# A two-layer hybrid mixer: the order of the retention decay tables, the tokens' squares and the turned modulation rows in the opening

### Which function is being tuned?

```python
silu_c = jax.nn.silu(c)
silu_cc = jax.nn.silu(c_ctx)[None, :]
mod_l = (silu_c @ w_mod[layer] + b_mod[layer])[:, None, :]      # (1, 1, 6144)
mod_c = (silu_cc @ w_mod[layer] + b_mod[layer])[:, None, :]
sh1_l, sc1_l, g1_l, sh2_l, sc2_l, g2_l = jnp.split(mod_l, 6, axis=-1)
h_l = rms_norm(x, g_norm1[layer]) * (1.0 + sc1_l) + sh1_l       # x: 256 latent tokens x 1024
h_c = rms_norm(ctx, g_norm1[layer]) * (1.0 + sc1_c) + sh1_c     # ctx: 256 context tokens x 1024
...
pl = split_cols(h_lat @ w_in)                                   # first use of h
...
log_g = jax.nn.log_sigmoid(ret_decay)                           # (2, 4) of each layer
decay_in = jnp.where(mask[None], jnp.exp(log_gamma[:, None, None] * jnp.where(mask, rel, 0.0)[None]), 0.0)
q_dec = jnp.exp(log_gamma[:, None] * (idx + 1.0 - shift)[None, :])
k_dec = jnp.exp(log_gamma[:, None] * (BLOCK - 1.0 - idx)[None, :])
```

### What was edited?

On ScalarE the loop over the squares of x moves behind the decay exponentials. On VectorE the loop that copies the transposed x moves behind the decay tables and the columns taken from them. On TensorE the spread of 1/rms for the first normalisation is issued ahead of the transposes of the first modulation rows; the later call of `norm` stays for layer 1 alone. No operation is added or removed.

```diff
--- before.py
+++ after.py
@@ -674,7 +674,6 @@
                 pe.wait_ge(mod_landed[k], 16)
                 last = mod_multiply(psB, 2, k, modfirst[k])
             last.then_inc(mod_used, 1)
-            turn_rows(0, 0, psB[:, 3])
 
             def norm(k, T):
 
@@ -682,6 +681,9 @@
                 for b in range(T // P):
                     last = mm(psB[:, 1, b * P:(b + 1) * P], stat[:, 0, b:b + 1].broadcast_to([P, P]), ident[:])
                 last.then_inc(rinv_spread, 1)
+
+            norm(0, TOK)
+            turn_rows(0, 0, psB[:, 3])
 
             def h_arrived(k, c):
                 pe.wait_ge(h_split, k * KC + c + 1)
@@ -914,7 +916,7 @@
                 T = blocks_of(l) * P
                 if l:
                     mean_square(2 * l, KC - 1, 1, TOK, False, True)
-                norm(2 * l, TOK)
+                    norm(2 * l, TOK)
 
                 for u in range(MIX_UNITS):
                     s, blocks = u % 2, mix_blocks(l, u)
@@ -1257,10 +1259,6 @@
                 x = xT[:, c, 0:T] if isinstance(c, int) else xT[:, ds(c, 1), 0:T].rearrange("p o n -> p (o n)")
                 f(sqr[:, slot, 0:T], x, ACT.Square).then_inc(squares, 1)
 
-            for c in range(KC):
-                act.wait_ge(x_placed, c + 1)
-                square(0, c, c % 2, TOK, c < 2)
-
             act.wait_ge(lg_ready, 1)
             step(f(lgx[:, 1, :], lgx[:, 1, :], ACT.Exp, scale=-1.0))
             f(lgx[:, 1, :], lgx[:, 1, :], ACT.Ln, bias=1.0).then_inc(lg_steps, 1)
@@ -1278,6 +1276,10 @@
                         col = (l * 2 + d) * NH + hd
                         last = f(tmp[:, n % 2, d * P:(d + 1) * P], rel[:, d, :], ACT.Exp, scale=lgx[:, 2, col:col + 1])
                     last.then_inc(decay_exp, 1)
+
+            for c in range(KC):
+                act.wait_ge(x_placed, c + 1)
+                square(0, c, c % 2, TOK, c < 2)
 
             def root(k, ap):
                 act.wait_ge(ms_ready, k // ROOTS * (ROOTS - 2) + k % ROOTS)
@@ -1595,9 +1597,6 @@
                 step(V.tensor_scalar(gsc[:, l, second], mod[:, l, SC2 if second else SC1], 1.0, None, ALU.add))
                 step(tt(gsc[:, l, second], gsc[:, l, second], w, ALU.mult))
 
-            for c in range(KC):
-                dve.wait_ge(x_turned, c + 1)
-                V.tensor_copy(xT[:, c, :], psA[:, c % 4, :]).then_inc(x_placed, 1)
             dve.wait_ge(lg_landed, loaded(lg_landed))
             step(V.tensor_scalar(lgx[:, 1, :], lgx[:, 0, :], -1.0, None, ALU.mult))
             tt(lgx[:, 1, :], lgx[:, 0, :], lgx[:, 1, :], ALU.max).then_inc(lg_ready, 1)
@@ -1620,6 +1619,9 @@
                 for l in range(DEPTH):
                     step(V.tensor_copy(cdec[rows, l], expcol[rows, 3, l].rearrange("p d (c a) -> p d c a", a=2)[:, :, :, a]))
 
+            for c in range(KC):
+                dve.wait_ge(x_turned, c + 1)
+                V.tensor_copy(xT[:, c, :], psA[:, c % 4, :]).then_inc(x_placed, 1)
             def norm(k, T):
                 l, second = divmod(k, 2)
                 nb = T // P
```

### What does the profiler show before the change?

The page is one execution under the profiler, slowest core; times in us unless marked ns, Lnnn a source line. Parts: engine busy times, 40 slices in busy tenths (PEclk is TensorE's granted clock), DMA queues, the critical chain, the costliest instruction groups (busy, mean ns, idle before and its releaser), DMA issues.

```text
span 1778.4 us, 25983 instructions
## 1 busy us (share of the span) xinstructions
PE 1695.4 (95%) x9746; PEld 1458.5 (82%) x9746; DVE 1149.0 (65%) x1478; ACT 836.6 (47%) x1101; POOL 23.1 (1%) x46
## 2 busy tenths in 40 slices
PE   5999899999999999999989899997999999999998
PEld 3888678888877887888879779996888888888887
DVE  3646446344425773476456666654898988898886
ACT  4423544222225332222343454334777777777774
POOL 0000000000000000000000000000000000000000
PEclk9899999999999999999989999996999999999999
DMA  8555203333224663486234305544898998998994
GB/s 311 204 213 178 84 1 95 95 95 95 95 71 121 195 184 90 116 290 206 76 105 133 99 16 165 166 136 139 303 362 320 352 340 318 350 338 321 348 334 167
DMA packets 209205, 339.17 MB, mean 191 GB/s; under 512 B 13760, under 2 KB 152536, under 8 KB 202976
## 3 DMA queue, kind: packets, MB, share of 16 engines
q1 hardware_dynamic: 201424, 295.24, 48.6%
q0 software_dynamic: 5920, 42.47, 6.5%
q10 hardware_dynamic: 1776, 0.27, 0.1%
HBM read 336.89 MB, written 1.05 MB: 190 GB/s over the span
## 4 chain that ended last, share of the span: by engine, by line
PE 92%; DVE 4%; ACT 3%; issue 1%; DMA 0%; SPq 0%; DVEq 0%; ACTq 0%
PE psA L612 69%; PE psB L612 19%; PE psB L749 1%; DVE wlo L1545 1%; ACT whi L1231 1%; PE psA L1092 1%; ACT L1231 1%; DVE tmp L1545 1%; PE psB L1069 0%; DMA xrows<-ctx 0%; PE psA L670 0%; DVE hf L1645 0%; ACT expT L1231 0%; PE psB L703 0%; DVE mix L1545 0%
## 5 line engine op out<-in xcount | busy, mean ns | idle before, releaser
L1231 ACT ACTIVATE whi<-raw 128x1024 fp32r<-128x1024 f32 x212 | 212.9, 1052 | 603.7 <-PE psA L612 552.5
L1545 DVE TENSOR_TENSOR wlo<-raw,whi 128x1024 fp32r<-128x1024 f32 x212 | 250.0, 1222 | 308.7 <-ACT whi L1231 307.9
L1545 DVE TENSOR_TENSOR elo<-eraw,ehi 128x896 fp32r<-128x896 f32 (+2 forms) x384 | 396.0, 1086 | 52.9 <-ACT ehi L1231 52.3
L1231 ACT ACTIVATE ehi<-eraw 128x896 fp32r<-128x896 f32 (+2 forms) x384 | 342.5, 945 | 120.3 <-PE psA L612 67.7
L612 PE MATMUL psA<-hhi,whi 128*128 128x512 f32 (+1 forms) x864 | 311.1, 360 | 4.9 <-DVE hlo L1659 2.9
L612 PE MATMUL psA<-hlo,whi 128*128 128x512 f32 (+1 forms) x864 | 310.0, 359 | 0.0
L612 PE MATMUL psA<-hhi,wlo 128*128 128x512 f32 (+1 forms) x864 | 309.8, 359 | 0.0
L612 PE MATMUL psA<-ehi,ghi 128*128 128x512 f32 (+1 forms) x512 | 188.2, 368 | 2.4 <-issue 2.4
L612 PE MATMUL psA<-elo,ghi 128*128 128x512 f32 (+1 forms) x512 | 188.5, 368 | 0.0
L612 PEld LDWEIGHTS psA<-hhi,whi 128*128 128x128 f32 x864 | 163.8, 190 | 29.9 <-issue 3.2
L612 PE MATMUL psA<-ehi,glo 128*128 128x512 f32 (+1 forms) x512 | 188.1, 367 | 0.0
(11 more groups left out here) (265 smaller groups left out, 2477.3 us busy)
## 6 DMA issues: line engine op xcount, KB each, us to landing
eraw<-moe_w SPq DMA_DIRECT2D x256, 448.0 KB, 5.1
raw<-w_in SPq DMA_DIRECT2D x104, 512.0 KB, 4.6
eraw<-moe_w SPq DMA_DIRECT2D x96, 512.0 KB, 5.5
raw<-ffn_w SPq DMA_DIRECT2D x60, 512.0 KB, 4.2
modffn<-w_mod POOLq DMA_DIRECT2D x24, 1024.0 KB, 5.1
modmix<-w_mod POOLq DMA_DIRECT2D x16, 1024.0 KB, 6.4
modfirst<-w_mod SPq DMA_DIRECT2D x8, 1024.0 KB, 16.7
raw<-w_branch SPq DMA_DIRECT2D x16, 512.0 KB, 4.5
```

The source lines that it names most:

```text
L1231: return nc.scalar.activation(out, in_, func, **k)
L1545: return V.tensor_tensor(out, a, b, op)
```

### What were the times without the change?

| what | value |
|---|---|
| median of 3 runs (1779.21 to 1785.35) | 1779.22 us |
| the profiled execution, its own time | 1780.29 us |
| its span | 1778.4 us |
| TensorE busy in the span | 95% |
| issue of the load of ctx, and its landing | 5.50 us, 8.0 us later |
| issue of the load of `rel` (two issues of 0.47 us earlier), to landing | 3.7 us |
| VectorE's 8 copies of x | 14.83 to 20.8 us, 0.66 us each from the fourth on |
| first matmul of the first projection unit | 51.15 us |

### Did it help?

The kernel needs nearly the same time, 0.33% more.

The changed kernel takes 1788.64 us (median of 13 runs, 1776.24 to 1791.27) against 1780.43 us for the kernel before (median of 13 runs, 1779.21 to 1785.35); the ratio is 1.0033, 95% interval 1.0018 to 1.0048. 1777.0 us was forecast, with 1779.9 us as the upper end. The profiled execution of the changed kernel took 1790.55 us, its span 1788.7 us, at a mean granted clock of 0.966. Five of the 13 runs (1790.55 to 1791.27 us) show that clock or 0.965; two were much shorter, 1776.24 and 1777.62 us at 0.977 and 0.975. The trace is that of one of the longer runs.

The account below looks back on a forecast made before the run. The prediction took a chain across engines, not TensorE at its peak, to bound the opening. Products ending at 42.3 us and an unchanged 3.65 us put the first scaled chunk 2.3 us earlier, giving 1777.0 us, range 1774.5 to 1779.9.

Parts of the forecast that it names:

- The decay work: Decay work on ScalarE and VectorE, put ahead of x: starts at 8.7 us, ends at about 20.8.
- The stretch from the copied rows to the first scaled chunk: Set by VectorE's low parts of the weights: unchanged at 3.65 us, first scaled chunk at about 46.0 against 48.28.
- the decay work would no longer be waited for: After the last modulation product: the decay work, until 44.50 us before, leaves its place as the last wait.
- the order of the spread and the turned rows: Before the first scaled chunk: root and spread are done beside the copy of the rows, leaving 3.65 us unchanged.
- The end of the last transpose: Transposes of x on TensorE: copies of x begin about 6 us later, last transpose ends at about 25.4, not 19.76.
- the 2.3 us that the first scaled chunk would come earlier: End of the opening: first scaled chunk at about 46.0 us against 48.28, 2.3 us earlier.
- a start of the products at half clock: Mean squares and modulation products after TensorE's idle stretch: 1 us added, last product at 42.3 us instead of 41.3.
- The forecast's own way to slower: Clock at half through most products: 22 us instead of 15.9, kernel 1782.5 us; slower by over 0.5% had chance 0.02.

### Why was the prediction wrong?

**The cause.** With the decay work ahead of x, TensorE stands idle for 4.39 us between the fourth and the fifth transposed chunk of x. Its granted clock falls to half at about 20.3 us, in that gap, and stays there through all mean squares and modulation products (the products), which take 29.0 us instead of 15.9. That is 13.1 us, more than the 9.0 us of waiting for the decay work that the change removed. Two things make it up, and runs show each:

- The gap. With it filled by plain products or by transposes the clock was full behind it, the products took 21.7 us in the trace, and the kernel 1781.91 or 1781.29 us instead of 1788.64. The clock still fell in the midst of the products, near 33.2 and 32.7 us.
- The products. With the gap filled and one plain product of 128x128 by 512 columns added to each chunk the clock stayed full, and the eight chunks took 23.5 us with eight products more. With the added products alone and the gap left, the clock fell in the gap and was back near 30.9 us; the ten runs took 1784.29 to 1787.73 us. With nothing added it stayed at half for 29 us of unbroken work.

So it is these products that leave the clock low. The profile shows them as thin: one moved column (128x1) for a mean square, 32 columns of weights (128*32) for a modulation product. That it is their thinness that does it is inferred from what the added product changed.

**The sum, as measured.** From the start of the products to the first scaled chunk of x, in the profiled executions:

| step | before, us | after, us | difference |
|---|---|---|---|
| products begin | 19.76 | 25.18 | +5.4 |
| products last | 15.87 | 29.02 | +13.1 |
| wait for decay work until the rows are copied | 9.00 | 0.02 | -9.0 |
| copy of the rows to the first scaled chunk | 3.65 | 3.52 | -0.1 |
| first scaled chunk | 48.28 | 57.74 | +9.5 |

Of the 5.4 us in the first row, 1.2 are the clock's too: the last sixteen transposes of x took 3.67 us at half clock and, begun at the same 21.50 us, 2.45 in the kernel with transposes in the gap. Without these 1.2 and the 13.1 us the first scaled chunk would come 4.9 us earlier than in the kernel before instead of 9.5 later, by this estimate.

The first projection unit starts 9.46 us later (60.61 against 51.15), and the profiled spans differ by 10.3 us. The remaining 0.8 us arises later, and its cause is open.

**What was right.** The decay work was forecast for 8.7 to 20.8 us and ran from 8.70 to 20.7. The stretch from the copied rows to the first scaled chunk was forecast unchanged, at 3.65, and took 3.52. That the decay work would no longer be waited for held: 9.00 us of waiting became 0.02. That the order of the spread and the turned rows costs nothing was assumed, and with that order alone in the kernel before it took 1780.75 us against 1780.72.

**What came out by luck.** The end of the last transpose was forecast for 25.4, and the products began at 25.18. But the forecast counted no half clock there. At full clock, in the kernel with transposes in the gap, the sixteen transposes ended at 23.95, so the forecast was about 1.5 us late, and the half clock made up for it. The 1777.0 us was also counted from 1779.22, the median of three runs, less the 2.3 us that the first scaled chunk would come earlier; from the median of 13, 1780.43, the same step gives 1778.1. Neither changes which step failed.

**The step that failed.** "I add 1 us for a start of the products at half clock." The fall was foreseen, its cost was 13.1 us. The forecast gave no row for the 1 us, and a cost that small means that the clock is back soon after the products begin. In the first projection unit of the kernel before it did come back in unbroken work: the unit begins at 51.15 us, and the clock is full from about 56.2.

```profile
54.00:56.00 2.00, 2.00 (x12) 2.00 (x11) 2.00 (x5) 1.98 (x5) 0.00 (x0) 0.50 0.00 0
56.00:58.00 2.00, 2.00 (x17) 2.00 (x17) 2.00 (x6) 1.75 (x5) 0.00 (x0) 0.95 0.03 8
```

But that unit's matmuls have 128 columns of weights and 256 moved, and the products here were not followed by a return in 29 us. The forecast's own way to slower, the clock at half through most of the products, was the right mechanism with too small a price: it had 22 us for the products and 1782.5 us for the kernel (1782.1 by its own terms, once the 1 us is taken back), where 29.0 and 1788.64 were measured.

**What the order is worth at full clock.** With twenty transposes in the gap the shortest of ten runs took 1774.65 us, at the highest mean clock of its runs (0.978), about 6 us under the kernel before; the longest, 1785.46 us, had 0.969. The changed kernel's own 13 runs spread in the same way, 1776.24 us at a mean clock of 0.977 and 1791.27 at 0.965. So the forecast gain was there to be had in some runs, and in the others, it seems, the clock was lost in the gap or in the products; there is no trace of a short run that would show it. The mean clock does not explain all of the spread. Two runs of the changed kernel (1788.1 and 1788.2 us) carry 0.98, and so do, at 0.978 to 0.980, four of ten (1786.75 to 1789.45 us) of the kernel with the decay columns behind the copies of x. Why these are long is open.

**Busy, and the clock.** TensorE was busy for 10.00 of 10 us at a granted clock of 0.50, and for 29 us on end. The Trainium skill, page "TensorE: Matmul & The Clock Gate", section "Part 1: The HAM clock gate", has throttling as the default state and activity as what releases it. By that, 29 us of busy TensorE would have released it; the trace shows that being busy in the profile's sense is not enough.

Twenty transposes in the gap kept the clock full across it, as five plain products did (1781.29 and 1781.91 us), and with the decay columns moved behind the copies of x, which left a gap of 2.69 us, the clock had fallen at about 20.4 us and was back at about 23.9, behind sixteen transposes. The same page of the Trainium skill, section "Part 4: PE-mode transpose", says that transposes do not count as busy in the same way. The measurement decides against it for this form of transpose, float32 through the identity matrix.

**What stays open.** Why the kernel before held the full clock through its 15.9 us of the same products in its profiled execution, when with the gap filled it fell after about 9 us of them. Why sixteen transposes at half clock were followed by a return where the gap was 2.69 us (they ran from 19.90 to 23.3 us) and not in the changed kernel (21.50 to 25.2 us); the kind of work alone does not settle when the clock comes back. Which of the two, the mean squares or the modulation products, leaves it low was not tested apart. One dense product had run when the clock came back near 30.9 us, in the one trace of that kernel, so how much of such work it takes is not shown. That the runs of the kernel before near 1785 us, at a mean clock of 0.970 instead of about 0.974, are early falls in the products is argued only; there is no trace of one.

### What carries over to other kernels?

Before a producer is moved ahead of what feeds TensorE, read which idle stretch that opens on TensorE and what it runs next. If the next work is thin, price it at half clock to its end, not for its first microseconds: here that turned a gain of 4 to 6 us, seen in the shortest runs, into a loss of 8. A short dense product (128x128 by 512 columns) among thin ones can pay for itself where the clock has fallen: eight of them made the slow phase shorter (26.3 instead of 29.2 us) and the kernel took 1785.47 us instead of 1788.64. It still did not beat the kernel before, and in a kernel whose clock never falls they are added work.

### What did the runs show of the hardware?

- TensorE busy without a break for 29 us stayed at half clock, with mean squares of 1.87 us and modulation products of 1.93 us a chunk, against 1.05 and 1.06 at full clock.
- The clock can fall inside unbroken thin work: near 33.2 and 32.7 us in the two runs with the gap filled, about 9 us into the products.
- An idle stretch of 2.69 us was followed by a fall, half a microsecond after work had begun again; one of 4.39 us had the fall inside it.
- With one plain product of 128x128 by 512 columns added to each chunk, the clock stayed full for the 23.5 us of the products; where it had fallen in the gap, it came back near 30.9 us, some 6 us into the products.
- Transposes of 128x128 in float32 kept the clock full across the gap as plain products did (1781.29 and 1781.91 us).
